# Row sums split around the gated merges, and two constant loads moved to another engine's queue

## What was changed

In the loop over the merges the row sums of an even `m` above 0 no longer stand as a pair ahead of the merge: one stands before it and one behind it. The two of `m` = 9 are parted too: the first goes between the two block splits, the second stays. Number and order of the row sums are the same. Apart from that, the loads of `c` and of the first constants are issued on ScalarE's queue, ahead of its first activation, and no longer on SyncE's.

```diff
         def _(sp):
-            sp.dma_start(ccol[:, 0, :], A["c_cols"]).then_inc(c_in, 16)
-            sp.dma_start(cst[:, 0:NFIRST], consts[:, 0:NFIRST]).then_inc(cst_in, 16)
-
             sp.dma_start(x[:], A["x"].rearrange("o (c p) d -> p (o c) d", p=P)).then_inc(x_in, 16)
...
         def _(act):
             A_ = nc.scalar.activation
 
+            act.dma_start(ccol[:, 0, :], A["c_cols"]).then_inc(c_in, 16)
+            act.dma_start(cst[:, 0:NFIRST], consts[:, 0:NFIRST]).then_inc(cst_in, 16)
             act.wait_ge(c_in, 16)
...
-                def merge_rows(m):
-
-                    for n in range(merge_sums[m]):
-                        ada_sum(l, len(mixer_sums) + sum(merge_sums[:m]) + n)
+                def merge_rows(m, i=None):
+
+                    for n in (range(merge_sums[m]) if i is None else (i,)):
+                        if n < merge_sums[m]:
+                            ada_sum(l, len(mixer_sums) + sum(merge_sums[:m]) + n)
...
                     if m % 2 == 0 and m > 0:
-                        merge_rows(m)
+                        merge_rows(m, 0)
                     if m == 7:
                         split_block(l, j + RING + 1)
                     merge(m)
                     if m == 0:
                         merge_rows(m)
                         lru_out()
+                    elif m % 2 == 0:
+                        merge_rows(m, 1)
                     if m == 2:
                         lru_low()
                     if m % 2 == 1:
...
                         if m == 11:
                             merge_rows(m)
+                        if m == 9:
+                            merge_rows(m, 0)
                         if m < HEADS:
                             probabilities(m // 2)
                         split_block(l, j + RING + 2)
                     if m in (9, 10):
                         merged_lo(m - 9)
                     if m % 2 == 1 and m < 11:
-                        merge_rows(m)
+                        merge_rows(m, 1 if m == 9 else 0)
```

## The computation

```python
c_act = jax.nn.silu(c)
for l in range(DEPTH):
    mod = c_act @ ada_w[l] + ada_b[l]          # (1, 6144)
    sh_m, sc_m, g_m, sh_f, sc_f, g_f = jnp.split(mod, 6, axis=-1)
    h = modulate(rmsnorm(x, mix_pre_g[l]), sh_m, sc_m)
    ...
    merged = gates[:, :, 0] * y_lru + gates[:, :, 1] * y_ret + gates[:, :, 2] * y_mla
    y = merged @ w_out
    x = x + g_m[:, None, :] * rmsnorm(y, mix_post_g[l])
    ...
```

## Baseline

| | |
|---|---|
| device time, median (three runs) | 939.22 us (939.08 to 944.42) |
| the profiled execution | 939.09 us |
| its span in the trace | 937.2 us |
| TensorE busy | 914.4 us (98%) |
| VectorE busy | 733.2 us (78%) |
| ScalarE busy | 535.0 us (57%) |
| row sums outside the start (line 1152) | 66, mean 1219 ns each |
| idle time of VectorE ended by a tile of `adw` landing | 36.8 us, 13 times |
| share of the DMA engines, 0 to 39 us | 0.98, 364 GB/s |

### Its profile

How to read it: one execution, slowest core, us unless ns; L and a number is a source line. 1 busy time by engine, 2 the same in 40 slices (tenths; PEclk the granted TensorE clock), 3 DMA queues, 4 the chain that set the end, 5 groups by cost and what they waited for, 6 DMA issues and landing times.

```text
span 937.2 us, 16974 instructions
## 1 busy us (share of the span) xinstructions
PE 914.4 (98%) x6752; PEld 858.0 (92%) x6752; DVE 733.2 (78%) x992; ACT 535.0 (57%) x715; POOL 81.7 (9%) x158
## 2 busy tenths in 40 slices
PE   6999999999999999999999999999999999999997
PEld 6899999999978999999979999999998799999996
DVE  4989888788787887886886888887888787666766
ACT  4456776555358555553673585944554764555554
POOL 0122202000000020000001220200000000000000
PEclk9999999999999999999999999999999999999999
DMA  9889877666882677776545985867657366556451
GB/s 355 299 257 303 270 233 245 225 203 204 327 286 102 227 258 251 258 246 200 201 143 169 282 263 203 278 202 251 224 206 278 125 207 198 179 180 207 140 190 46
DMA packets 135132, 209.06 MB, mean 223 GB/s; under 512 B 5536, under 2 KB 104224, under 8 KB 135072
## 3 DMA queue, kind: packets, MB, share of 16 engines
q1 hardware_dynamic: 121248, 162.87, 53.0%
q0 software_dynamic: 13824, 45.36, 13.5%
HBM read 204.28 MB, written 1.05 MB: 219 GB/s over the span
## 4 chain that ended last, share of the span: by engine, by line
PE 76%; DVE 9%; DMA 6%; ACT 5%; issue 3%; SPq 2%; DVEq 0%; ACTq 0%
PE banks L1785 71%; DMA adw<-in_ada_rows 4%; DVE w_lo L1159 4%; DMA raw<-in_w_in 2%; ACT w_hi L631 2%; SPq L455 1%; DVE adw L1152 1%; PE banks L2056 1%; PE banks L1906 1%; PE banks L1925 1%; DVE EF L1687 1%; DVE EF L1622 1%; ACT pbuf L940 0%; ACT AB L858 0%; PE banks L1801 0%
## 5 line engine op out<-in xcount | busy, mean ns | idle before, releaser
L1785 PE MATMUL banks<-h_lo,w_hi 128*128 128x256 f32 x1504 | 423.6, 282 | 2.2 <-DVE h_lo L1220 2.2
L1785 PE MATMUL banks<-h_hi,w_lo 128*128 128x256 f32 x1504 | 420.0, 279 | 0.0
L1785 PE MATMUL banks<-h_hi,w_hi 128*128 128x256 f32 x1504 | 419.7, 279 | 0.0
L1785 PEld LDWEIGHTS banks<-h_lo,w_hi 128*128 128x128 f32 x1504 | 282.7, 188 | 5.6 <-issue 4.0
L1785 PEld LDWEIGHTS banks<-h_hi,w_lo 128*128 128x128 f32 x1504 | 282.8, 188 | 0.9
L1785 PEld LDWEIGHTS banks<-h_hi,w_hi 128*128 128x128 f32 x1504 | 282.7, 188 | 0.0
L1159 DVE TENSOR_TENSOR w_lo<-raw,w_hi 128x2048 fp32r<-128x2048 f32 x96 | 219.3, 2288 | 27.4 <-ACT w_hi L631 26.4
L631 ACT ACTIVATE w_hi<-raw 128x2048 fp32r<-128x2048 f32 x96 | 182.6, 1911 | 98.0 <-PE banks L1785 78.9
L1687 DVE SCALAR_TENSOR_TENSOR EF<-banks,par,EF 128x254 f32<-128x254 f32 (+1 forms) x176 | 76.8, 477 | 57.4 <-ACT EF L1011 52.7
L1711 DVE TENSOR_TENSOR w_lo<-raw,w_hi 128x2048 fp32r<-128x2048 f32 x42 | 96.0, 2285 | 21.5 <-ACT w_hi L1030 21.5
L1152 DVE SCALAR_TENSOR_TENSOR adw<-adw,cbc 128x1024 f32<-128x1024 f32 x66 | 80.2, 1219 | 37.2 <-DMA adw<-in_ada_rows 36.8
(11 more groups left out here) (280 smaller groups left out, 1245.8 us busy)
## 6 DMA issues: line engine op xcount, KB each, us to landing
raw<-in_w_in SPq DMA_DIRECT2D x52, 1024.0 KB, 6.7
raw<-in_ffn_w_up SPq DMA_DIRECT2D x44, 1024.0 KB, 5.1
adw<-in_ada_rows POOLq DMA_DIRECT2D x80, 512.0 KB, 5.6
raw<-in_ffn_w_down SPq DMA_DIRECT2D x22, 1024.0 KB, 4.9
raw<-in_w_out SPq DMA_DIRECT2D x8, 1024.0 KB, 6.8
raw<-in_ret_wo SPq DMA_DIRECT2D x4, 1024.0 KB, 6.5
raw<-in_lru_wo SPq DMA_DIRECT2D x4, 1024.0 KB, 5.1
raw<-in_mla_wo SPq DMA_DIRECT2D x4, 1024.0 KB, 7.1
```

What stands on the lines that cost most here:

```text
L1785: ins = MM(ps, lhs, rhs, start=first and n == 0, stop=last and n == 2)
```

## Expected

The prediction took TensorE to bound the kernel, busy for 914.4 of 937.2 us. From 939.2 us it took 2.2 us for the merges and 0.6 us for the start, giving 936.4 us, range 934.4 to 939.2.

## On the chip

New time over old: 0.9942, so faster.

| | before | after |
|---|---|---|
| device time, median (eight runs each) | 939.23 us (938.74 to 944.42) | 934.07 us (933.25 to 936.09) |
| ratio, with its 95% interval | 1 | 0.9942 (0.9930 to 0.9954) |
| the profiled execution and its span | 939.09, 937.2 us | 934.81, 932.9 us |
| VectorE idle until a tile of `adw` landed | 36.8 us, 13 times | 20.5 us, 12 times |

The kernel is 5.2 us faster, 0.6%. Lines moved a little: the merges (1622 and 1624 before) are 1621 and 1623 after, the row sum is 1151, the softmax's first step 1578, the probabilities 1597, the matmul helper 1789.

A forecast was written before the change was run, and what follows sets the result against it.

The forecast's parts named there:

- The mechanism: In the merges: the tile lands when it did, the merge runs within the wait, the softmax starts about 1.3 us sooner.
- Faster, but within 1%: Whole kernel: 936.4 us forecast against 939.2; chance of within 1% 0.96, faster or slower by over 1% 0.02 each.
- the 7.25 us before merge 6: Layer 0, before the sixth merge: VectorE was said to stand still 7.25 us for a row tile to land.
- the merges' term: Softmax and merges of both layers: 2.2 us gained of the 3.7 us that TensorE loses waiting there.
- The discount: In the merges: 2.2 of 3.7 us counted, as some comes back where the later sum holds up another split.
- The term of the start: Kernel start: x and sixteen row tiles move up 0.91 us on SyncE's queue; 0.6 us gain counted, DMA engines being full.
- almost 3 us of slack: Kernel start: the broadcast of c may come later, since it ends at 6.65 us and is first used at 9.59.
- the forecast head start: Kernel start: the loads move up by 0.91 us and the head ends earlier by part of that, 0.6 us.

## Afterwards

### Why the prediction was right in kind and wrong in size

The main cause: in the kernel before, VectorE, which goes through its instructions in order, had every even merge above 0 stand behind a pair of row sums of which one waited for its tile to land (2.4 to 4.2 us each time). TensorE waited in two of these places in each layer, once for the softmax behind merge 6 and once for merge 10 itself. By the starts of the matmuls this cost 4.3 us, and the stretches that hold it became 4.8 us shorter. With the merge ahead of the late sum these stalls are gone. The new order of the row sums alone took 934.14 us, against 939.22 before and 934.07 for the whole change. Merely turning each pair and its merge round, with nothing parted, took 934.26 us.

The mechanism was forecast rightly at merge 6. The prediction said that the tile would land when it did and that the merge, about 1.3 us, would be done within the wait. In the trace the late sum of merge 6 starts at 220.90 us before and 220.95 after, and the probabilities start at 229.22 and 227.95 us, 1.27 us sooner. At merge 10 it went otherwise: the first tile of the pair was summed 3.55 us sooner in layer 0, and the merge started 4.80 us sooner, more than forecast. "Faster, but within 1%" was right as well. One row was misread without bearing on the sum: the 7.25 us before merge 6 are the transfer of the tile from its issue to its landing. VectorE did other work in the first part of it and stood still for 4.22 us.

The step that failed is the size of the merges' term. The prediction took 3.7 us of TensorE's idle time in the merges and counted 2.2 of it. The stretch from the attention to the residual sum became 2.6 us shorter in layer 0 and 2.2 in layer 1, 4.8 together. The error has two parts:

- The discount had no row behind it. Some of the gain was to come back where the later sum holds up another split; it did not. After the change TensorE has no wait for a merge or the softmax left. Each stall was shorter than the 1.3 us by which the prediction had the merge or the softmax move, and that was reason to count all four in full.
- The idle time in the list of waits is less than a stall costs. The row gives 1.00 us before the transposes, but from the start of the matmul ahead of them to their own start it is 1.27 us, where it is 0.12 without a stall: 1.15 us. A matmul of 256 columns shows as 0.28 us long though the next one starts 0.12 us after it, so 0.16 us of each stall hides in the modelled tail. By starts the four stalls cost 1.15 + 1.16 + 1.12 + 0.88 = 4.3 us. Some 0.3 of the remaining half microsecond is a slower restart: after a stall the first matmul of the output projection holds up the next for 0.34 us in both layers, where it is 0.26 and 0.22 without one, and the six transposes take 0.63 us to the next matmul, where it is 0.57 and 0.58. The last 0.2 us are not explained.

The Trainium skill says in "Perfetto Trace Analysis", section "Identifying the Most-Contended Engine", that TensorE's matmul busy time is not a good measure of how close a kernel comes to the hardware's limit, because pipelined matmuls look smaller in the trace. In this trace they mislead the other way: a matmul is drawn 0.28 us long where the next starts 0.12 us later, and the idle time comes out too small.

The term of the start, 0.6 us for the loads, cannot be told from nothing: the loads alone took 938.66 us, ratio 0.9997 (0.9987 to 1.0007). The broadcast of `c`, which the prediction gave almost 3 us of slack, used it up: the constants took 6.0 us from issue to landing beside the bulk of `x`, 2.8 us ahead of it, and the broadcast of `c` ended at 9.83 us, where its first use had been at 9.59 us. That delayed the first row sum by only 0.27 us, and the second half of `h`, for which TensorE waits then, was even ready sooner: at 38.32 us, and at 38.86 with the loads alone, where the four profiles with the loads on SyncE's queue have 38.89 to 39.34. So at most a part of the forecast head start is there. In both profiles with the moved loads, though, TensorE then ran its next matmuls at half pace for 3 us, and the same 408 matmuls took 52.19 us instead of 50.99. That the loads bring this is not shown: the kernel before had as low a mean clock (0.991 or 0.992) in seven of 16 runs.

With the merges at 4.8 us and the start at nothing the same sum gives 934.4 us, 0.3 above the measured time, which is less than the scatter of single runs (933.25 to 936.09). The forecast of 936.4 us, and its lower bound of 934.4 us, failed on the merges' term.

### What to carry to other kernels

On an engine that works in order, put work that another engine is waiting for ahead of background work that may have to wait for a transfer; the wait then overlaps what is needed anyway, and nothing has to be made faster. To size a stall of TensorE, subtract the usual distance between the starts of two matmuls from the distance across the stall, and do not use the idle time of the list. When each stall is shorter than the time by which its cause moves, count it in full unless a row names what would take it back.

### What the runs showed of the hardware

In two profiles a wait of TensorE at the start was followed by matmuls at half pace. In the profile after it idled for 2.36 us until 38.32 us, and from 39.11 to 42.10 us its matmuls of 512 columns started 0.43 us apart, then 0.23. The granted clock was 0.73 from 20 to 39 us and 0.93 from 39 to 65 us, 1.00 in both before. The granted clock does not show every such stretch: before, the first matmuls of this kind, from 30.0 to 35.7 us, also started 0.43 us apart, at a recorded 1.00. A pitch of 0.43 us is 512 columns at the lower of the two levels, 1.2 GHz. The kernel with the loads alone showed the same after an idle time of 2.59 us. The kernel with the row sums alone idled for 2.31 us there and then showed 0.23 us from the third matmul on, so that a wait of about that length was not always followed by it; the cause is open, and no run varied it.

The Trainium skill gives in "TensorE: Matmul & The Clock Gate", section "Wait — 56ns, not 53.3ns?", 426.7 ns between starts at 512 columns cold and 215.7 ns warm; the trace agrees with the first (0.43 us) and lies a little above the second (0.23 us).

A small load that is issued beside a bulk load on another queue landed late here: the constants (131.5 KB) needed 6.0 us from issue to landing beside `x` (1 MB), and 6.5 us with the loads alone, against 2.8 us when they were issued ahead of it.
